# Turning the later half of a norm's tiles between the first two weight chunks, in a four-layer hybrid step on one core

### Which function is being tuned?

```python
for l in range(DEPTH):                       # DEPTH = 4, kinds 0, 1, 2, 0
    kind, j = l % N_MIXERS, l // N_MIXERS
    shift_p, scale_p, gate_p = ada_modulation(c_ctx[None, :], ada_w[l], ada_b[l])
    shift_s, scale_s, gate_s = ada_modulation(c, ada_w[l], ada_b[l])
    hp = rms_norm(xp, norm_pre[l]) * (1.0 + scale_p) + shift_p
    hs = rms_norm(xs, norm_pre[l]) * (1.0 + scale_s) + shift_s
...
    xp = xp + gate_p * rms_norm(op, norm_post[l])
    xs = xs + gate_s * rms_norm(os_, norm_post[l])
```

### What does the change do?

Layer 0's norm stays as it is. In layers 1 to 3:

- Tiles 8 to 15 are turned in banks 4 to 7 alone (tile `k` in bank `4 + k % 4`). For tiles 8 to 11 the turns of token tile 0 stay ahead; the other two turns each come after PE's first weight chunk. All three turns of tiles 12 to 15 come after its second chunk (`norm_late`).
- PE's first group waits only for the tiles 0 to 3 to be taken from its banks, and no longer for tiles 12 to 15.
- Chunk 1 of `u1` and `q3` is split inside the norm: by ACT behind the second quarter's cast, by DVE behind the second quarter's subtraction. DVE takes tiles 9 and 11 only after that.

In all layers the one-bank groups (`krope`, `glr`) lie in bank 3. In layer 0, `krope` waits for the S5 work that used that bank (`s5_k_done`).

```diff
+def banks_of(name):
+    return range(3, 4) if banks_used(name) == 1 else range(banks_used(name))
...
-                for m in range(banks_used(name)):
+                for n_tile, m in enumerate(banks_of(name)):
...
+        SPLIT_IN_NORM = [f"{('q', 'u', 'glr')[l % 3]}{l}" for l in layers if l != layers[0]]
...
-                    if s == 1 and name[:3] == "glr":
+                    if (g, s) == (0, 1) and name in SPLIT_IN_NORM:
                         pass
...
+        def turned_bank(l, k):
+            return banks[k % 8] if l == layers[0] or k < 8 else banks[4 + k % 4]
...
+                    for k in (3, 4, 5, 6, 7, 11, 12, 13, 14, 15) if first else (3, 4, 5, 6, 7, 8, 9, 10, 11):
+                        pe_norm_turn(l, k, t)
...
+        def norm_late(pe, l):
+            def between(s):
+                if s < 2:
+                    for k in range(8 + 4 * s, 12 + 4 * s):
+                        pe.wait_ge(norm_taken[k % 2], 8 * (parked(l) - 1) + (k - 4) // 2 + 1)
+                        for t in (0, 1, 2) if s else (1, 2):
+                            mm = pe_norm_turn(l, k, t)
+                        mm.then_inc(norm_turned, 1)
+            return between
...
-                nc.tensor.wait_ge(norm_taken[m % 2], 8 * (parked(l) - 1) + 4 + m // 2 + 1)
+                if l == layers[0]:
+                    nc.tensor.wait_ge(norm_taken[m % 2], 8 * (parked(l) - 1) + 4 + m // 2 + 1)
+                elif m < 4:
+                    nc.tensor.wait_ge(norm_taken[m % 2], 8 * (parked(l) - 1) + m // 2 + 1)
...
+            if l == 0:
+                pe.wait_ge(s5_k_done, HB)
             group_sums(pe, f"krope{l}", 0, [P])
...
+                if q == 1 and l % 3 != 2 and l != layers[0]:
+                    split_chunk("act", f"{'qu'[l % 3]}{l}", 0, 1)
...
+                split_h("dve", [1])
+                if l % 3 != 2:
+                    split_chunk("dve", f"{'qu'[l % 3]}{l}", 0, 1)
+                for k in (9, 11):
+                    take(k)
+                split_h("dve", [2])
+                for k in (13, 15):
+                    take(k)
...
-                nc.vector.tensor_copy(krT[:, 0:TOK], banks[0][:, 0:TOK])
-                bank_free(nc.vector, 0)
+                nc.vector.tensor_copy(krT[:, 0:TOK], banks[3][:, 0:TOK])
+                bank_free(nc.vector, 3)
...
-            group_sums(pe, f"glr{l}", 0, [2 * GRANK], bank_wait=first_banks(l), inputs=f"norm{l}")
+            group_sums(pe, f"glr{l}", 0, [2 * GRANK], bank_wait=first_banks(l), inputs=f"norm{l}", between=norm_late(pe, l))
```

More of the change, by code:

```diff
@@ L278, in taken_before @@
         def taken_before(name, g, m):
-            return sum(banks_used(k[0]) > m for k in groups_[:groups_.index((name, g))])
+            return sum(m in banks_of(k[0]) for k in groups_[:groups_.index((name, g))])
         def chunk_landed(eng, name, g, s):
@@ L359, in group_sums @@
                         if tiles is not None:
-                            width = tiles[m]
-                            at = sum(tiles[:m])
+                            width = tiles[n_tile]
+                            at = sum(tiles[:n_tile])
                             for n, (wp, hp) in enumerate(((hi, hT_hi), (hi, hT_lo), (lo, hT_hi))):
@@ L746, in pe_program, with turned_tile, turned_latents, pe_norm_turn @@
                 pe_out(pe, l)
[L748 to L753, removed]
+        def turned_bank(l, k):
+            return banks[k % 8] if l == layers[0] or k < 8 else banks[4 + k % 4]
+        def turned_tile(l, k, t):
+            early = 8 <= k < (KT if l == layers[0] else 12)
+            return turned_bank(l, k)[:, 384:512] if early and t == 0 else turned_bank(l, k)[:, t * P:(t + 1) * P]
+        def turned_latents(l, k):
+            return turned_bank(l, k)[:, CTX:TOK]
+        def pe_norm_turn(l, k, t):
+            return nc.tensor.matmul(turned_tile(l, k, t), x[:, t, k * P:(k + 1) * P], root_diag[:, t, :],
+                                    start=True, stop=True, skip_group_check=True)
         def pe_norm(pe, l):
-            def turn(k, t):
-                return nc.tensor.matmul(turned_tile(k, t), x[:, t, k * P:(k + 1) * P], root_diag[:, t, :],
-                                        start=True, stop=True, skip_group_check=True)
+            first = l == layers[0]
             for t in range(NT):
@@ L1057, in act_norm @@
                     act.wait_ge(norm_turned, KT * n + k + 1)
-                    nc.scalar.activation(h32[:, k, 0:CTX], turned_tile(k, 0), ACT.Identity,
+                    nc.scalar.activation(h32[:, k, 0:CTX], turned_tile(l, k, 0), ACT.Identity,
                                          scale=G_scale[:, k, 0:1], bias=mod[:, l, k, 0:1])
-                    nc.scalar.activation(h32[:, k, CTX:TOK], turned_latents(k), ACT.Identity,
+                    nc.scalar.activation(h32[:, k, CTX:TOK], turned_latents(l, k), ACT.Identity,
                                          scale=G_scale[:, k, 1:2], bias=mod[:, l, k, 1:2]).then_inc(norm_taken[0], 1)
@@ L1236, in dve_norm @@
                 split_chunk("dve", f"glr{l}", 0, 1)
[L1237 to L1241, removed]
+            if l == layers[0]:
+                for k in (9, 11):
[3 more added lines that the diff above has]
+                    take(k)
+            else:
+                split_h("dve", [1])
+                if l % 3 != 2:
+                    split_chunk("dve", f"{'qu'[l % 3]}{l}", 0, 1)
+                for k in (9, 11):
+                    take(k)
+                split_h("dve", [2])
+                for k in (13, 15):
+                    take(k)
             if l == 2:
@@ L1244, in dve_norm @@
                 nc.vector.tensor_copy(banks[5][:, :], silu_placed(5, 1))
-            split_h("dve", [2, 3])
+            split_h("dve", [2, 3] if l == layers[0] else [3])
         def dve_gates(l):
@@ L2520, in pe_s5 @@
                 group_sums(pe, f"u{l}", g, [P] * 4, bank_wait=first_banks(l) if g == 0 else None,
-                           inputs=f"norm{l}" if g == 0 else None)
+                           inputs=f"norm{l}" if g == 0 else None, between=norm_late(pe, l) if g == 0 else None)
             for g in range(4):
```

32 lines of the change are left out of this document (17 added, 15 removed).

### What does the profiler show before the change?

One profiled execution on the slowest core, in us unless ns is written; L12 is line 12 of the kernel. 1 busy time (PEld: TensorE's weight loads), 2 busy tenths in 40 slices (PEclk: granted clock), 3 DMA queues, 4 the chain that ended last, 5 costly groups with the idle time before them and its releaser, 6 DMA issues.

```text
span 3151.4 us, 46793 instructions
## 1 busy us (share of the span) xinstructions
PE 2944.1 (93%) x18919; PEld 2589.2 (82%) x18919; DVE 1969.1 (62%) x4137; ACT 1042.6 (33%) x1399; POOL 523.9 (17%) x416
## 2 busy tenths in 40 slices
PE   5799999999899999889898999999898999999998
PEld 2588879978688999779786877987787999987787
DVE  4499977745576666747686673764386774235543
ACT  1433432233324222233324243233324223323332
POOL 2034333100242110005443000000143000000000
PEclk7799999999899999999999999999999999999999
DMA  9899996621375897767675342653375665421132
GB/s 379 315 329 350 356 324 206 243 81 41 117 267 204 230 269 268 267 271 273 234 259 186 139 150 99 213 193 107 121 258 213 218 215 172 129 87 54 54 134 94
DMA packets 242727, 639.70 MB, mean 203 GB/s; under 512 B 22464, under 2 KB 55904, under 8 KB 217424
## 3 DMA queue, kind: packets, MB, share of 16 engines
q1 hardware_dynamic: 215232, 524.58, 48.0%
q0 software_dynamic: 27280, 112.13, 10.1%
HBM read 564.68 MB, written 71.91 MB: 202 GB/s over the span
## 4 chain that ended last, share of the span: by engine, by line
PE 77%; DVE 8%; DMA 7%; ACT 4%; DVEq 2%; issue 1%; POOL 1%; ACTq 1%; SPq 0%; POOLq 0%
PE bank L363 37%; PE bank L367 19%; DMA raw<-in_ada_w 3%; PE bank L960 3%; PE bank L954 3%; PE bank L975 2%; DVE w_lo L562 2%; PE bank L1001 1%; PE bank L2612 1%; ACT hT_hi L631 1%; DMA s_in_dram<-arena 1%; PE bank L979 1%; DVE arena L2236 1%; ACT w_hi L546 1%; PE bank L1552 1%
## 5 line engine op out<-in xcount | busy, mean ns | idle before, releaser
L546 ACT ACTIVATE w_hi<-raw 128x2048 fp32r<-128x2048 f32 (+2 forms) x352 | 520.1, 1496 | 1201.2 <-PE bank L363 619.9
L363 PE MATMUL bank<-hT_hi,w_hi 128*128 128x384 f32 (+1 forms) x2608 | 886.5, 340 | 24.4 <-DVEq L615 9.1
L363 PE MATMUL bank<-hT_lo,w_hi 128*128 128x384 f32 (+1 forms) x2608 | 876.7, 336 | 0.0
L363 PE MATMUL bank<-hT_hi,w_lo 128*128 128x384 f32 (+1 forms) x2608 | 876.6, 336 | 0.0
L562 DVE TENSOR_TENSOR w_lo<-raw,w_hi 128x2048 fp32r<-128x2048 f32 (+3 forms) x286 | 466.3, 1649 | 462.5 <-ACTq L547 458.4
L363 PEld LDWEIGHTS bank<-hT_hi,w_hi 128*128 128x128 f32 (+1 forms) x2608 | 492.4, 189 | 40.8 <-issue 25.7
L363 PEld LDWEIGHTS bank<-hT_lo,w_hi 128*128 128x128 f32 (+1 forms) x2608 | 492.2, 189 | 1.5
L363 PEld LDWEIGHTS bank<-hT_hi,w_lo 128*128 128x128 f32 (+1 forms) x2608 | 491.9, 189 | 1.4
L367 PE MATMUL bank<-w_hi,hT_hi 128*128 128x512 f32 x1056 | 417.2, 395 | 10.6 <-DVEq L563 4.6
L367 PE MATMUL bank<-w_lo,hT_hi 128*128 128x512 f32 x1056 | 413.6, 392 | 0.0
L367 PE MATMUL bank<-w_hi,hT_lo 128*128 128x512 f32 x1056 | 413.3, 391 | 0.0
(11 more groups left out here) (343 smaller groups left out, 2943.2 us busy)
## 6 DMA issues: line engine op xcount, KB each, us to landing
raw<-in_ada_rows SPq DMA_DIRECT2D x128, 1024.0 KB, 5.7
raw<-in_ada_w SPq DMA_DIRECT2D x64, 1024.0 KB, 8.8
raw<-in_mla_w_in SPq DMA_DIRECT2D x64, 768.0 KB, 7.0
raw<-in_gla_w_in SPq DMA_DIRECT2D x48, 1024.0 KB, 5.1
raw<-in_mla_w_in SPq DMA_DIRECT2D x40, 1024.0 KB, 5.2
raw<-in_mla_w_out SPq DMA_DIRECT2D x32, 1024.0 KB, 5.4
raw<-in_s_w_in SPq DMA_DIRECT2D x32, 1024.0 KB, 8.5
s_out_dram<-arena POOLq DMA_DIRECT2D x32, 512.0 KB, 6.0
```

Of the source, the lines that this page charges most:

```text
L363: mm = nc.tensor.matmul(banks[m][0:width, 0:TOK], wp[:, k, at:at + width], hp[:, kt, :], start=(first and n == 0), stop=(last and n == 2))
L546: nc.scalar.activation(dst, src_, ACT.Copy)
```

### What were the times without the change?

| | us |
|---|---|
| median of 3 runs (3147.64 to 3148.23) | 3147.65 |
| the profiled execution's own time | 3153.16 |
| its span, first to last instruction | 3151.4 |
| PE busy in it | 2944.1 (93%) |
| DVE, ACT, POOL busy | 1969.1, 1042.6, 523.9 |
| mean granted clock of TensorE | 0.966 |

### Did it help?

About level: a run takes 0.36% more time than it did.

| | us |
|---|---|
| kernel before, median of 4 runs (3147.64 to 3148.68) | 3147.94 |
| changed kernel, median of 4 runs (3156.72 to 3165.85) | 3161.15 |
| ratio of the two, with its 95% interval | 1.0036 [1.0021, 1.0051] |

The changed kernel is slower: 13.2 us by the medians, 6.6 to 16.1 us by the interval (0.0021 and 0.0051 of 3147.94; the medians' own quotient, 1.0042, lies in it). The forecast was 17.1 us more, 3164.8, with a range from 3156 to 3172. Its profiled execution took 3162.21 us. Of the runs used further down, one of the kernel before (3371.93, at a granted clock of 0.826, beside `e5_c1` and `e6_fill`) was slow as a whole and is left out.

What follows compares the result with a forecast made beforehand. PE bounds the kernel (77% of the 3151.4 us span). Layers 1, 3, 2 and bank 3: 9.8 + 7.85 + 3.6 - 6.4 - 0.6 = +14.3, plus 2.8 clock: +17.1, 3164.8 us; range 3156 to 3172.

Steps and rivals of the forecast that it cites:

- The stall at chunk 2: Norms: chunk 2's split stands behind late takes; PE idles 7.5 us in layer 1, 6 to 7 before `q3`'s; chance 0.67.
- chunk 2 not held up: Rival: chunk 2's high part is done before the late tiles; about -7 us, 3140.5; chance 0.08.
- The clock at the first chunks: Layers 1 to 3: first chunks may run at half clock behind a 3.99 us idle; loss 0 to 5.6 us.
- the half: First chunks of layers 1 to 3: 2.8 us taken from the possible clock loss of 0 to 5.6.
- By layer: Norm costs before the first chunks' clock: layer 1 +9.8 us, layer 2 +3.6, layer 3 +7.85.
- the deduction for bank 3 in layer 2: At `qa2`: 0 to 2.0 us off for slow matmuls behind the wait bank 3 removes; +4.55 taken as +3.6.
- layer 0 -6.4, layer 3 -0.6: `krope` in bank 3: layer 0 loses a 4.37 us wait and 2.0 of slow clock; layer 3 gains 0.57.
- the gain is lost again: Rival: DVE's low parts or modulation loads make PE wait later in `gate0`; up to +23.5 us, 3171.2; chance 0.12.
- The absorbed delay: Rival: PE's 7.73 us wait in the S5 readout takes up layer 1's delay; +9.4 us, 3157.0; chance 0.13.

Runs made afterwards that it cites:

- e5_c1: Against e1_bank3: chunk 1 of `u1` and `q3` split inside the norm, turns left as before; 3134.78 us, ratio 0.9954 to the kernel before.
- e6_fill: Changed kernel plus identity matmuls in PE's idle time before first chunks (layers 1 to 3) and chunk 2 of `u1` and `q3`; 3154.51 us, ratio 1.0016.
- e3_c2: Changed kernel with chunk 2 also split inside the norm, ahead of the takes of tiles 12 to 15; 3160.34 us, ratio 1.0036 to the kernel before.
- e4_c23: Against e3_c2: chunk 3 also split inside the norm, behind the takes of tiles 12 to 15; 3150.38 us, ratio 1.0009 to the kernel before.
- e10_base: Kernel before with only the one-bank groups moved to bank 3, e1_bank3 once more; 3137.33 us, ratio 0.9969 to the kernel before.
- e7_late1: Changed kernel with late turns and in-norm split in layer 1 alone, bank 3 kept; 3147.24 us, 9.9 above e10_base.
- e8_late2: Changed kernel with late turns in layer 2 alone, bank 3 kept; 3143.43 us, 6.1 above e10_base.
- e1_bank3: Kernel before with only the one-bank groups (`krope`, `glr`) moved to bank 3; 3137.41 us, ratio 0.9968 to the kernel before.

### Why was the prediction right?

**The stall at chunk 2: right.** Layer 1's chunk 2 was to start behind 7.5 us of idling, and the wait is 6.98; in layer 3 it was 6.7 (2449.2 - 2442.5) against 6.17. The half microsecond is hand-overs: the fourth cast starts 0.99 us behind the last turns (1013.61 - 1009.78 - 2.84) where I had 1.36 (1020.7 - 1019.34), and PE starts 0.08 behind the low part (1019.59 - 1017.22 - 2.29) where I had 0.3. What queues on ACT was the deciding point of the rival on the other side, chunk 2 not held up. It fell by the ACT rows above, and `e3_c2` and `e4_c23` show that whatever split comes next is held in its turn.

**The clock at the first chunks: all three fell, and the reason for the half was unsound.** I took half of 0 to 5.6 us because an idle of 3.99 lay between rows that fell and one that did not. The idle was 3.82, and all three first chunks fell to the lower level, in layer 2 for the last 4 of its 12 matmuls. The Trainium skill (TensorE: Matmul & The Clock Gate, section on loop structure) says that a loop with a long wait between its matmuls lets the clock fall; the trace agrees with it here, at a mean of 0.57 in the 4.00 us from 989.70. In size the half was still near: from its first matmul to the turn behind it the first chunk takes 9.96, 2.73 and 7.92 us in layers 1 to 3, and in `e6_fill`, at full clock, 8.40, 2.09 and 6.32. That is 1.56, 0.64 and 1.60 us lost, 3.8 together and not 5.6, since the first matmuls still ran at full clock.

That was luck in part. The row that kept me at half, 3.03 us of waiting at full clock, is one execution's. In `e10_base`, which has the same instructions there, the same wait before chunk 1 of `q3` was followed by a mean of 0.70, in `e7_late1` (3.01 us) and `e8_late2` (3.04) of 0.50, in `e1_bank3` (3.04) of 1.00. In the kernel before an idle of only 2.02 us, before the second chunk of `glr2`, was followed by 0.50. First `e10_base`, then the kernel before:

```profile
2425.63 0.41 PE L368 MATMUL bank<-hT_hi,w_hi 128*128 128x384 f32 x1 [3.01 <-DVEq L568]
```

```profile
2425.63:2429.44 3.81, 3.81 (x16) 3.81 (x17) 3.51 (x5) 0.00 (x0) 2.27 (x5) 0.70 0.90 281
```

```profile
1718.65 0.50 PE L363 MATMUL bank<-hT_hi,w_hi 128*32 128x384 f32 x1 [2.02 <-ACT scratch L1060]
```

```profile
1718.65:1722.00 3.35, 3.35 (x11) 1.89 (x12) 2.31 (x3) 1.67 (x2) 0.05 (x1) 0.50 0.02 5
```

So the length of the last idle alone does not tell whether the clock falls.

**By layer.** With its half of the first chunk's clock, layer 1 was put at 9.8 + 1.0 = 10.8 and costs 9.9; layer 3 at 7.85 + 1.0 = 8.85 and costs 10.3; layer 2 at 3.6 + 0.8 = 4.4 net of bank 3's gain there. Alone it costs 6.1, from which that gain has to come off. `qa2` starts 35.25 us behind the norm's first turn; forecast was 1734.35 - 1699.36 = 34.99. In the traces, against `e1_bank3`, the layers are 11.1, 5.6 and 8.8 us late; the forecast, without the deduction for bank 3 in layer 2, was 10.8, 5.4 (4.55 + 0.8) and 8.85. So the norm was sized rightly: 17.1 + 7.0 + 0.95 = 25.05 forecast, 25.5 in the traces, 21.8 and 23.8 by the medians, with some 4 to 6 us of uncertainty.

**The mis-sized term: bank 3.** The step "layer 0 -6.4, layer 3 -0.6" gave -7.0; measured are -10.7 and, on another chip, -9.8. The miss to account for is 3164.8 - 3161.15 = 3.65, itself not far outside the noise. In layer 0 the step was right by its rows: the 4.37 us wait and the half clock behind it are gone and nothing took their place, so the rival *the gain is lost again* falls. From layer 0's first turn to layer 1's, the two profiled kernels with bank 0 take 867.2 and 865.0 us and the ten with bank 3 855.5 to 862.7, 858.2 in the mean: some 8 us, where the forecast had 6.4. Part of the rest is layer 2's: I had put `qa2`'s shorter wait and its clock into layer 2's net cost as a small deduction (4.55 to 3.6), but they are a gain of bank 3 by itself, 0.8 us of earlier start and six matmuls more in the next 7 us. Counted that way 7.95 was forecast, and 1.9 to 2.8 us of the miss are bank 3's. That the step was too small is not shown by time: the lower ends of the measured gains, 6.0 and 5.4 us by the intervals, hold the forecast.

**The absorbed delay: hardly.** The rival gave back up to 7.7 us in the S5 readout. The wait there fell by 1.5 to 3.8 us, but of the 11 us of delay all except 0.1 to 0.9 arrive behind it, and layer 1 alone still costs 9.9. It is no reason for the total.

**Open.** Why `e3_c2` is not faster than the changed kernel, when in its profiled execution the waits in layers 1 and 2 are shorter, was not separated from the scatter of single runs; nor was `e5_c1` from `e1_bank3`.

### What carries over to other kernels?

Before work of the bounding engine is moved behind its own later step, look at what waits for it on the other engines: on an engine that works in order a waiting take holds everything queued behind it, here the split of the very chunk that PE needs next, and PE paid 7 us for 2.6 us of earlier start. Look first whether the late operand can be made earlier inside the existing order, as `e5_c1` does by its rows. Two changes in one diff should be measured apart: here a gain of 10 us was hidden in a loss of 24.

### What did the runs show of the hardware?

An idle of 3.82 us on TensorE behind a burst of turns was followed by matmuls at 1.2 GHz in all three layers, though not from their first one on: in layer 1 two of them ran at full pace and in layer 3 six before the pace halved. Behind one and the same wait of 3.0 us the granted clock was 1.00 in two profiled executions and 0.50 to 0.70 in three, and once 0.50 behind 2.02 us. Identity matmuls in the idles of 3.8 and 6 to 7 us kept it at 1.00; that brought the next group 3.5 us forward in layer 1 and nothing in layer 3. One run of the same kernel differed from another by up to 18 us (3139.15 to 3157.54), while its medians on four occasions lay between 3147.11 and 3148.59; those of `e1_bank3` and its repetition agreed to 0.1 us (3137.41 and 3137.33), which is better than their intervals promise. A profiled span alone does not tell this: `e3_c2`'s profile spans 3150.2 us, and its median is 3160.34.
